# A last output projection in two column halves, with its additions on one engine

### What does this kernel compute?

```python
D_MODEL, BATCH, SEQ, DEPTH = 1024, 2, 8192, 2
POOL_WINDOWS = (2, 4, 8, 16)
...
for l in range(DEPTH):
    hn = rmsnorm(x, pre_norm[l])
    proj = jnp.einsum('bsd,dc->bsc', hn, w_in[l])
    # b_a, c_a, h_a, z_a, u_b, z_b: six slices of 512 columns of proj
    ...
    y_a = b_a * causal_depthwise_conv3(c_a * h_a, conv_w[l], conv_b[l])
    y_a = y_a * jax.nn.silu(z_a)
    y_b = multiscale_pool(u_b, w_pool[l], pool_scale[l]) * jax.nn.silu(z_b)
    y = jnp.concatenate([y_a, y_b], axis=-1)
    out = jnp.einsum('bsc,cd->bsd', y, w_out[l])
    x = x + rmsnorm(out, post_norm[l])
```

### What does the change do?

The output projection of the last tile runs as two halves of 208 columns, each with its own sums, norm, scalings, additions and stores, so that the second half's matmuls run while the first half is normalised and added. VectorE does all the additions of that tile. The eight projections of the tile before it (to its left) are given to three blocks of the last tile, as 3, 3 and 2, where all four blocks had 2 each; its norm and first four scalings and additions then fall into the fourth block, and the other four right behind it.

```diff
--- before.py
+++ after.py
@@ -125,6 +125,8 @@
         pre = norm_of(*(tiles[n + 1] if n + 1 < len(tiles) else (DEPTH, 0)))
         oms = out_of(*tiles[n - 1])
         share = [oms[2 * j:2 * j + 2] for j in range(NJ)]
+        if n == len(tiles) - 1:
+            share = [oms[0:3], oms[3:6], oms[6:8], []]
         if n == 2:
             share = [out[2:8], oms[0:2], oms[2:5], oms[5:8]]
         for j in range(NJ):
@@ -137,15 +139,21 @@
                 put(("LO", 1, 0, 0))
             if n == NT + 1 and j == 0:
                 put(("LO", 1, 1, 0))
-    first, second = finishing
+    last = finishing.pop()
     l, i = tiles[-1]
-    out = out_of(l, i)
     put(*pooled)
     put_sums(0)
-    put(*first[2], *out[0:2], *first[3], *first[4], out[2], ("SM", l, 0, i), out[3], ("SM", l, 1, i), *second[1],
-        *second[3], out[4], ("SM", l, 2, i), out[5], ("SM", l, 3, i), *second[4], out[6], ("SM", l, 4, i),
-        out[7], *[("SM", l, m, i) for m in (5, 6, 7)], ("OR", l, 0, i))
-    put(*[("OX", l, m, i) for m in range(KC)])
+    put(*last[1], *last[3], *last[4])
+    for h in range(2):
+        for m in range(KC):
+            put(("OM", l, KC * h + m, i))
+            unsummed.append(("OM", l, KC * h + m, i))
+            put_sums(2)
+            if h == 1 and m < 4:
+                put(("OX", l, 2 * m, i), ("OX", l, 2 * m + 1, i))
+        put_sums(0)
+        put(("OR", l, h, i))
+    put(*[("OX", l, KC + m, i) for m in range(KC)])
     return order
 
 
@@ -166,7 +174,7 @@
 
     def on_dve(s):
 
-        return s[1] == DEPTH - 1 and s[3] == NT - 1 and s[2] % 2 == 1
+        return s[1] == DEPTH - 1 and s[3] == NT - 1
 
     nA = count("AC")
     nB = count("BU")
@@ -178,6 +186,7 @@
     nSM = count("SM")
     nOR = count("OR")
     nOX = count("OX")
+    additions = list(nOX)
     silus = list(nSilu)
     pools = list(nB)
     nXP = {s: n + 1 for n, s in enumerate(s for s in nOX if not on_dve(s))}
@@ -271,6 +280,22 @@
         usaved = sem("usaved")
         ya_done = sem("ya_done")
 
+        def part_of(l, b, i):
+
+
+            if (l, i) != (DEPTH - 1, NT - 1):
+                return b, slice(0, W)
+            return b % KC, slice(W // 2 * (b // KC), W // 2 * (b // KC) + W // 2)
+
+        def norm_number(l, b, i):
+
+            return nOR[("OR", l, b // KC, i)]
+
+        def x_added_by(n):
+
+            s = additions[n - 1]
+            return (x_added_dve, nXD[s]) if on_dve(s) else (x_added, nXP[s])
+
         def pc(c):
             return par_sb[:, c:c + 1]
 
@@ -334,7 +359,8 @@
                         else:
                             e.wait_ge(x_added, nXP[s])
                         n += 1
-                        e.dma_start(out=oT[i, :, m, :], in_=x_sb[:, i, m, :]).then_inc(d_out, 16)
+                        m, cols = part_of(l, m, i)
+                        e.dma_start(out=oT[i, :, m, cols], in_=x_sb[:, i, m, cols]).then_inc(d_out, 16)
                 e.wait_ge(d_out, 16 * n)
 
             @block.tensor
@@ -395,23 +421,25 @@
                         e.matmul(bank[:, 0:W], lhsT=wpool_sb[:, l, b, :], rhs=pb_sb[n % 2][:], start=True,
                                  stop=True).then_inc(group_done, 1)
                     elif kind == "OM":
-                        if b % 4 == 0:
+                        m, cols = part_of(l, b, i)
+                        if b in (0, 4):
                             e.wait_ge(d_wout[b // 4], 16 * (l + 1))
                         if b == 0:
                             e.wait_ge(ya_done, nA[("AC", l, NJ - 1, i)])
                             e.wait_ge(yb_done, nB[("BU", l, NJ - 1, i)])
                         bank = free_bank(s)
                         for k in range(KC):
-                            mm = e.matmul(bank[:, 0:W], lhsT=wout_sb[:, b, k, :], rhs=y_of(l, i)[:, k, :],
+                            mm = e.matmul(bank[:, cols], lhsT=wout_sb[:, m, k, :], rhs=y_of(l, i)[:, k, cols],
                                           start=(k == 0), stop=(k == KC - 1))
                         mm.then_inc(group_done, 1)
                     elif kind == "SM":
                         n = nSM[s]
-                        if b == 0 and n > KC:
+                        m, cols = part_of(l, b, i)
+                        if m == 0 and n > KC:
                             e.wait_ge(post_ln, n // KC)
                         e.wait_ge(sq_done, n)
-                        e.matmul(post_bank[:, 0:W], lhsT=ones_sb[:], rhs=sq_sb[n % NSQ][:], start=(b == 0),
-                                 stop=(b == KC - 1)).then_inc(sq_summed, 1)
+                        e.matmul(post_bank[:, cols], lhsT=ones_sb[:], rhs=sq_sb[n % NSQ][:, cols], start=(m == 0),
+                                 stop=(m == KC - 1)).then_inc(sq_summed, 1)
 
             @block.scalar
             def _(e):
@@ -478,22 +506,24 @@
                     elif kind == "OM":
                         n = nOM[s]
                         e.wait_ge(group_done, nG[s])
+                        m, cols = part_of(l, b, i)
                         if n > NOB:
-                            e.wait_ge(x_added, n - NOB)
-                        e.activation(out=ob_sb[n % NOB][:], in_=bank_of(s)[:, 0:W], func=AF.Copy).then_inc(ob_copied, 1)
+                            e.wait_ge(*x_added_by(n - NOB))
+                        e.activation(out=ob_sb[n % NOB][:, cols], in_=bank_of(s)[:, cols], func=AF.Copy).then_inc(ob_copied, 1)
                         if n > NSQ:
                             e.wait_ge(sq_summed, n - NSQ)
-                        e.activation(out=sq_sb[n % NSQ][:], in_=bank_of(s)[:, 0:W],
+                        e.activation(out=sq_sb[n % NSQ][:, cols], in_=bank_of(s)[:, cols],
                                      func=AF.Square).then_inc(sq_done, 1)
                     elif kind == "OR":
-                        n = nOR[("OR", l, 0, i)]
+                        n = nOR[s]
+                        _, cols = part_of(l, KC * b, i)
                         e.wait_ge(sq_summed, KC * n)
                         if n > 1:
                             e.wait_ge(ob_scaled, KC * (n - 1))
-                        e.activation(out=bl_sb[:], in_=post_bank[:, 0:W], func=AF.Ln, scale=1.0 / D,
+                        e.activation(out=bl_sb[:, cols], in_=post_bank[:, cols], func=AF.Ln, scale=1.0 / D,
                                      bias=pc(PC_EPS)).then_inc(post_ln, 1)
                         e.wait_ge(post_ln, n)
-                        e.activation(out=bl_sb[:], in_=bl_sb[:], func=AF.Exp, scale=-0.5).then_inc(post_rstd, 1)
+                        e.activation(out=bl_sb[:, cols], in_=bl_sb[:, cols], func=AF.Exp, scale=-0.5).then_inc(post_rstd, 1)
 
             @block.vector
             def _(e):
@@ -587,14 +617,15 @@
                                                in1=sz_sb[nSilu[z] % 3][:], op1=ALU.mult).then_inc(yb_done, 1)
                     elif kind == "OX":
                         n = nOX[s]
-                        e.wait_ge(post_rstd, nOR[("OR", l, 0, i)])
+                        m, cols = part_of(l, b, i)
+                        e.wait_ge(post_rstd, norm_number(l, b, i))
                         e.wait_ge(ob_copied, n)
                         ob = ob_sb[n % NOB]
-                        e.scalar_tensor_tensor(out=ob[:], in0=ob[:], scalar=pc(base + PC_POST + b),
-                                               op0=ALU.mult, in1=bl_sb[:], op1=ALU.mult).then_inc(ob_scaled, 1)
+                        e.scalar_tensor_tensor(out=ob[:, cols], in0=ob[:, cols], scalar=pc(base + PC_POST + m),
+                                               op0=ALU.mult, in1=bl_sb[:, cols], op1=ALU.mult).then_inc(ob_scaled, 1)
                         if on_dve(s):
                             e.wait_ge(ob_scaled, n)
-                            e.tensor_tensor(out=x_sb[:, i, b, :], in0=x_sb[:, i, b, :], in1=ob[:],
+                            e.tensor_tensor(out=x_sb[:, i, m, cols], in0=x_sb[:, i, m, cols], in1=ob[:, cols],
                                             op=ALU.add).then_inc(x_added_dve, 1)
 
             @block.gpsimd
```

### What does the profiler show before the change?

How to read it: one execution, slowest core, us unless ns; L and a number is a source line. 1 busy time by engine, 2 the same in 40 slices (tenths; PEclk the granted TensorE clock), 3 DMA queues, 4 the chain that set the end, 5 groups by cost and what they waited for, 6 DMA issues and landing times.

```text
span 543.0 us, 10145 instructions; the slowest of 8 cores (539.7 to 543.0 us)
## 1 busy us (share of the span) xinstructions
PE 500.1 (92%) x2760; PEld 271.9 (50%) x2760; DVE 348.0 (64%) x520; ACT 281.1 (52%) x517; POOL 193.2 (36%) x290
## 2 busy tenths in 40 slices
PE   2569999799999999999999999999999999999890
PEld 0225555455555555555555555555555555555440
DVE  0354675852787667666776777686666758774467
ACT  3262345354764755657374656547454755543450
POOL 4211131111551641254146117423622642252073
PEclk9998999899999999999999999999999999999995
DMA  8999990000000000005967402100200110020033
GB/s 230 184 166 224 186 269 18 1 1 1 2 1 2 1 0 2 1 1 83 156 112 118 75 5 39 41 1 22 75 33 1 70 59 1 1 97 33 0 127 126
DMA packets 11127, 34.81 MB, mean 64 GB/s; under 512 B 1216, under 2 KB 6720, under 8 KB 9664
## 3 DMA queue, kind: packets, MB, share of 16 engines
q0 software_dynamic: 3728, 17.04, 19.1%
q1 hardware_dynamic: 7344, 17.11, 9.4%
HBM read 42.67 MB, written 8.52 MB: 94 GB/s over the span
## 4 chain that ended last, share of the span: by engine, by line
PE 86%; DVE 5%; DMA 3%; issue 3%; ACT 2%; DVEq 0%; ACTq 0%; SPq 0%; POOLq 0%
PE bank L363 59%; PE bank L405 21%; PE bank L413 3%; PE bank L377 2%; DMA win<-w_in 2%; DVE s L557 2%; PE bank L395 1%; DMA x_sb<-xT 1%; DVE ob L593 1%; DVE pb L564 1%; ACT c L475 1%; DVE c L533 0%; ACT L439 0%; DVE xs L511 0%; ACT u L459 0%
## 5 line engine op out<-in xcount | busy, mean ns | idle before, releaser
L363 PE MATMUL bank<-xs,win 128*128 128x416 bf16 x1920 | 363.6, 343 | 10.3 <-DMA win<-w_in 6.4
L363 PEld LDWEIGHTS bank<-xs,win 128*128 128x128 bf16 x1920 | 189.5, 99 | 165.7 <-issue 19.5
L405 PE MATMUL bank<-y,wout 128*128 128x416 bf16 x640 | 125.6, 342 | 1.0 <-DVE y L585 1.0
L654 POOL TENSOR_TENSOR y<-c,sz 128x416 bf16<-128x416 f32 x40 | 47.0, 1174 | 185.5 <-DVE c L540 164.0
L663 POOL TENSOR_TENSOR x_sb<-x_sb,ob 128x416 f32<-128x416 f32 x76 | 93.6, 1247 | 48.6 <-DVE ob L593 48.2
L470 ACT ACTIVATE sz<-bank 128x416 f32<-128x416 f32 x80 | 41.4, 517 | 133.3 <-PE bank L363 133.1
L533 DVE SCALAR_TENSOR_TENSOR c<-ch,par_sb,c 128x416 f32<-128x416 f32 x80 | 52.6, 658 | 71.2 <-ACT c L475 67.0
L405 PEld LDWEIGHTS bank<-y,wout 128*128 128x128 bf16 x640 | 62.8, 98 | 51.4 <-issue 3.2
L511 DVE SCALAR_TENSOR_TENSOR xs<-x_sb,par_sb,pn 128x416 bf16<-128x416 f32 x80 | 63.5, 833 | 17.4 <-ACT pn L442 17.3
L483 ACT ACTIVATE ob<-bank 128x416 f32<-128x416 f32 x80 | 41.0, 513 | 52.5 <-PE bank L405 52.5
L593 DVE SCALAR_TENSOR_TENSOR ob<-ob,par_sb,bl 128x416 f32<-128x416 f32 x80 | 60.3, 788 | 10.7 <-ACT bl L496 10.7
(11 more groups left out here) (33 smaller groups left out, 244.6 us busy)
## 6 DMA issues: line engine op xcount, KB each, us to landing
x_sb<-xT SPq DMA_DIRECT2D x10, 832.0 KB, 15.7
oT<-x_sb SPq DMA_DIRECT2D x40, 208.0 KB, 2.0
win<-w_in POOLq DMA_DIRECT2D x7, 1024.0 KB, 14.9
wout<-w_out POOLq DMA_DIRECT2D x4, 1024.0 KB, 31.0
win<-w_in POOLq DMA_DIRECT2D x7, 512.0 KB, 17.1
win<-w_in POOLq DMA_DIRECT2D x6, 256.0 KB, 12.9
wpool<-w_pool POOLq DMA_DIRECT2D x1, 256.0 KB, 16.3
par_sb<-par SPq DMA_DIRECT2D x1, 68.5 KB, 1.8
```

Of the source, the lines that this page charges most:

```text
L363: mm = e.matmul(b[:, 0:W], lhsT=win_sb[j][:, q, k, :], rhs=xs_of(l, i)[:, k, :], start=(k == 0), stop=(k == KC - 1))
L405: mm = e.matmul(bank[:, 0:W], lhsT=wout_sb[:, b, k, :], rhs=y_of(l, i)[:, k, :], start=(k == 0), stop=(k == KC - 1))
L654: e.tensor_tensor(out=y_of(l, i)[:, b, :], in0=c_sb[n % 2][:], in1=sz_sb[z % 3][:], op=ALU.mult).then_inc(ya_done, 1)
```

### What were the times without the change?

| what | value |
|---|---|
| time, median of 3 runs | 543.12 us (542.7 to 544.28) |
| the profiled execution: time, span of the slowest core | 544.61 us, 543.0 us |
| spans of the 8 cores | 539.7 to 543.0 us, granted clock 0.973 to 0.981 |
| busy: TensorE, VectorE, ScalarE, GpSimd | 92%, 64%, 52%, 36% |
| TensorE busy in 505 to 510, 510 to 515, 515 to 520 us | 5.00, 2.48, 5.00 us; granted clock 1.00, 0.81, 0.85 |
| the chain that ended last, by engine | PE 86%, VectorE 5%, DMA 3%, issue 3%, ScalarE 2% |
| one weight load of 128 columns, mean | 98 ns |
| VectorE on 128x16, mean | 167 and 175 ns |
| ScalarE, copy and square of 128x416, mean | 513 ns each |

### Did it help?

Change in run time: +0.90%.

| | before | after |
|---|---|---|
| time, median of 6 runs each | 544.01 us | 548.47 us (548.14 to 548.97) |
| ratio after to before, 95% interval | | 1.0090 (1.0077 to 1.0104) |
| profiled execution: time, span of the slowest core | 544.61, 543.0 us | 548.42, 546.8 us |
| spans of the 8 cores | 539.7 to 543.0 us | 545.1 to 546.8 us |

The change makes the kernel 0.9% slower, 4.5 us by the medians. The 544.01 us of before is the median of six runs, three more than the table ahead of the prediction has. The profile is of core 7 in both kernels.

A forecast was written before the change was run, and what follows sets the result against it. TensorE bounds the kernel until about 510 us, then one chain: pooled path, last projection, norm, scalings and additions, stores. Terms -3.9+5.4+1.3+0.8+0.3 sum to +3.9 us, giving 547.0 us, range 544.3 to 549.3.

The forecast's parts named there:

- a saving of 0.8 us: At the kernel's end: half-wide copy, square, Ln and Exp were to save 0.8 us, part of the -3.9 us.
- The last projection starts 5.4 us later: Pooled path of the last block: pool additions start +3.8 us, GpSimd's additions beside VectorE's +1.0, two scalings before y +0.6.
- The shift ahead of the SiLU: Last block: two left-tile projections moved ahead of its SiLU, 2.8 us, and 0.2 more, delay the pool additions.
- The half-wide matmuls are bound by the weight loads, +1.3 us: Last projection: 128 half-wide matmuls take 98 ns each, the weight load's time, where 87 would be half: +1.3 us.
- Between the halves TensorE waits for a square, +0.8: Last projection: TensorE pauses between its two halves until a square is done, +0.8 us.
- the clock, +0.3: TensorE's clock stays low a little longer after a longer idle, +0.3 us.
- The end gets shorter by 3.9 us: Behind the last projection: half-wide scalings and additions save 3.1 us, half-wide copy, square, Ln and Exp 0.8.
- The reason given for that gain: Last scalings and additions: eight channel blocks take VectorE 10.1 us, as half the additions run beside GpSimd's at 1.26 us.
- The strongest case for the other side: Norm and scalings hide behind the last block, start slips only 1.8 us, loads overlap: 541.5 us; faster was given 0.08.

### Why was the forecast right, and which of its terms were not?

The main cause: the norm of the left tile (the tile before the last) and its first four scalings and additions, moved into the last block, delay y, the input that the last projection waits for. With these kept behind the last block, and everything else of the change in place, the kernel took 544.91 us (ratio to before 1.0022) where the whole change took 548.47 us (1.0090). That is 0.68%, about 3.7 us, of the 4.9 us that 0.90% comes to.

The runs in order, each with one more part of the change. The ratio goes by the slowest core. The last column is the median of the spans of all cores over all runs, which does not depend on the one slowest core; beside the fourth row before had 539.7 us, beside the second and third 540.0:

| what the kernel has of the change | ratio to before | median core |
|---|---|---|
| nothing | 1 | 540.0 us |
| halves, all of the last tile's additions on VectorE | 1.0006 | 541.5 us |
| and the left tile's projections moved ahead | 1.0022 | 542.1 us |
| and its norm in the last block | 1.0045 | 543.2 us |
| and four of its scalings and additions there: the whole change | 1.0090 | 546.1 us |

- **The time.** 547.0 us was forecast, +3.9 us; 548.47 us was measured, +4.5 us by the medians. The direction and the chain named as the bound, pooled path, last projection, norm and additions, were right. How near the sum came is in part luck: a term of 1.3 us that measured 0.2 and a saving of 0.8 us that was mostly lost stood against a table load that the sum did not have.
- **"The last projection starts 5.4 us later."** It started 4.9 us later on the profiled core (513.79 to 518.68 us). The step from SiLU to first pool addition was forecast at 5.74 us from the last tile's first block, which held a norm and two scalings already, and measured at 5.73 us. Behind it, 1.6 us more were forecast and 1.84 measured, but not as shared out: the pool additions beside GpSimd's took 1.53 us more (1.0 forecast), and from pooling matmul to y it was 0.31 us more (0.6 forecast for two scalings ahead of y), part of that the pooling matmul at the low clock. The shift ahead of the SiLU was 2.3 us for 3.0 on core 7, and 2.95 us by the medians of the eight cores.
- **What the shift consists of.** With only the scalings and additions put back behind the last block the kernel took 545.72 us (1.0045), so these cost about 2.4 us: two scalings stand ahead of the pool additions, and GpSimd's additions slow those (1.46 us for the first, against 0.61). The norm costs about 1.3 us more. The projections moved ahead of the last block's SiLU, 2.8 us of matmuls in the forecast, cost about 0.9 us in the time, with intervals that overlap. Why so little is argued from the traces and not tried by itself: with norm and scalings behind the last block, the chain to the end ran through VectorE's eight scalings, so an earlier last projection had to wait there anyway.
- **"The half-wide matmuls are bound by the weight loads, +1.3 us."** This step failed. Eight of 208 columns with one sum came every 0.80 us at full clock, against 1.58 us for 416 columns, so the sixteen groups took 0.2 us more than the eight. By the chain of waits eight of them take 0.71 us, 89 ns each. The weight load shown as 98 ns overlaps its neighbour: eight loads lie within 0.72 us. The Trainium skill, "TensorE: Matmul & The Clock Gate", section "Back-to-back issue gap", gives N/2.4 + 2.5 ns for one isolated matmul at full clock, an estimate of 89 ns for 208 columns and 176 ns for 416, and 131 ns for one of 512 columns in a stream with weight loads. Here the stream itself took 89 and 176 ns, as the formula for the isolated matmul has it; 176 ns for 416 columns is above the 131 for 512, and there the measurement decides.
- **Missing from the sum: a second table load.** Once the left tile's norm stands in the last block, that block's second SiLU reloads its own table, and the next Ln needs another load of 1.28 us. Between the halves it delays the first half's norm and holds the second half's squares back, for 0.77 us of TensorE's time. With the left tile's norm behind the last block this load is gone. With the redistribution alone (no halves) it stood openly on the path, ahead of the last scalings.
- **"Between the halves TensorE waits for a square, +0.8," and the clock, +0.3.** The wait was 0.56 us. The first 24 half-wide matmuls took 4.16 us, where 24 at full clock take 2.30; before, 24 of full width took 5.72 us, where the other cores took 4.38. So the low clock cost 1.9 us and not 1.3: +0.5. The whole stage grew by 2.4 us, as forecast, but by luck, from other parts: pause 0.56, table load 0.77, clock 0.5 and weight loads 0.2, less 0.3 for a shorter last wait; about 0.7 us are not accounted for.
- **What the sum could not see: the other cores.** It was made from core 7, the only one that already had the low clock in this stage before. On the seven others the stage took 13.85 us before and 17.32 to 18.48 us after. The median core lost 6.1 us over all runs, and the time, which goes by the slowest core, 4.5.
- **"The end gets shorter by 3.9 us."** The last scalings and additions shrank by 3.4 us (3.1 forecast). Of the 0.8 us for half-wide copy, square, Ln and Exp, copy and square gave 0.3 (TensorE waited 0.55 us for the last square, where it was 0.87). Ln and Exp gave nothing: from last sum to first scaling it took 1.87 us where it was 1.57, because the second half's Ln waited for VectorE to finish the first half's scalings and release the one buffer bl. With the even channel blocks added by GpSimd, VectorE was done in time and the same step took 1.22 us. The store gave 0.4 us.
- **The reason given for that gain was half wrong.** It named GpSimd's additions as what slows VectorE. With the even blocks given back to GpSimd the last stretch took 5.71 us and not 6.69, and the kernel 547.33 us (1.0069). The gain is the halving's; the choice of engine cost about 1 us. All additions on VectorE at full width was not tried.
- **The gain was also not the halves' own.** With the halves alone, and the redistribution undone, the kernel took 543.97 us, a ratio of 1.0006 (0.9994 to 1.0018) to before, and its median core took 1.5 us longer. The redistribution alone took 552.0 us (1.0157). So the halves gave back about 0.67%, 3.6 us, with the redistribution, and nothing without it: there VectorE was busy almost without a break from y to the end, and its left-tile scalings (9.46 us) held back the first half's norm by 2.62 us. With the redistribution alone VectorE stood idle for 15.39 us ahead of the last scalings, and the halves fill that idle time.
- **The strongest case for the other side**, norm and scalings hidden behind the last block and weight loads that overlap, 541.5 us, came true in the loads alone. The start slipped by 4.9 us and not 1.8: nothing of the output projection is left in that block to cover the wait, and its pooled path is the critical one. By the forecast's own terms that case adds up to 542.1 us (-3.9+1.8+0.8+0.3), not 541.5.

Open: why the redistribution alone took 1.7 us more than forecast. On its slowest core the last projection took 2.0 us longer than before, and the granted clock was 0.81 to 0.86 from 525 to 535 us, on most others 1.00. What picks the core was not tried.

### What carries over to other kernels?

Before moving work into a block, ask which engine's queue gates what follows the block: work from another tile, placed ahead of it there, delays it, even when that engine is idle for a third of the whole span, as VectorE is here. Splitting the tail in halves gains only where the engine that does the tail would stand idle; count what it still has to do from the moment the tail's input is ready. And look at which ScalarE functions alternate after the move, since one more switch can cost a table load on the path. Where the time goes by the slowest core, compare the other cores too: a change can cost them more than the one that was slow already.

### What did the runs show of the hardware?

- Matmuls of 208 columns ran at 89 ns each in a stream with a weight load of 128 columns for every one, although one load is shown as 98 ns; groups of eight with their sum came every 0.80 us, against 1.58 us for 416 columns, so halving the columns cost TensorE 1% of its pace.
- VectorE's half-wide operations on SBUF took 0.43 us (scaling) and 0.375 us (addition), against 0.64 us for a scaling of 416 columns and 0.60 us for an addition of 430 with no GpSimd operation beside them, so two halves cost a quarter to a third more than one whole.
- Beside a GpSimd addition, VectorE's pool addition on 430 columns took 1.46 us against 0.61 alone, but y, which VectorE computes from PSUM, took 0.64 us beside one as before. The Trainium skill, "SBUF — State Buffer", section "SBUF: two separate sides", describes the port pair of the two engines as "an exclusive lock" for VectorE operations with two SBUF inputs against GpSimd operations that read SBUF; on this the trace agrees, in that of these two operations only the one with two SBUF inputs grew.
- A switch of ScalarE's table cost 1.28 us and no more: with the redistribution alone the load ran from 536.42 us and Ln started at 537.71. The Trainium skill, "ScalarE: Activation LUTs", section "What ACT_TABLE_LOAD costs", has 1.28 us for the load and a drain of 1.38 us with it. The load agrees; the drain is not seen here, neither where ScalarE was idle before the load nor after the change in the last block, where the load (507.15 us) stood right behind another operation (to 507.13) and Ln followed at 508.44, and the measurement decides.
- TensorE, idle for 6.82 us and again for 1.29 us, was granted 0.67 of full clock on average from 509.0 to 518.6 us, and its next 24 matmuls of 208 columns took 4.16 us for 2.30 at full clock. On all eight cores they took 3.90 to 4.32 us.
- After idle times of 1.55 and 0.97 us, the same on every core, the clock at the start of the last projection differed from core to core of one execution: before, the first 24 matmuls of 416 columns took 5.72 us on one core and 4.38 on seven; with the halves alone, the first 24 of 208 took 3.62 and 3.65 us on two cores and 2.30 on six. What decides it was not tried.
